# Multiplying the prompt's softmax rows by their inverse sums on VectorE instead of GpSimd

## The edit

The 64 products (16 in each head group) leave GpSimd's queue. VectorE makes each one right behind the reciprocal that it needs, and signals the same semaphore to TensorE.

```diff
-                for i, (_, _, blk) in enumerate(PROMPT):
-                    n = ITEMS.index(PROMPT[i])
-                    at = stat_of(n)
-                    pool.reg_mov(units, g * NI + (n + 1))
-                    pool.wait_ge(set_up, SETUPS)
-                    pool.wait_ge(inv_sums_set, units)
-                    row = probs[:, i % DEEP, 0:(blk + 1) * P]
-                    nc.gpsimd.tensor_scalar(row, row, inv_sums[:, at:at + 1], None, ALU.mult).then_inc(scaled, 1)
...
                     dve.wait_ge(probs_set, g * NI + (i + 1))
                     nc.vector.reciprocal(inv_sums[:, at:at + 1], sums[:, at:at + 1]).then_inc(inv_sums_set, 1)
+                    if ITEMS[i][0] == "prompt":
+                        row = probs[:, PROMPT.index(ITEMS[i]) % DEEP, 0:(ITEMS[i][2] + 1) * P]
+                        dve.wait_ge(inv_sums_set, g * NI + (i + 1))
+                        nc.vector.tensor_scalar(row, row, inv_sums[:, at:at + 1], None, ALU.mult).then_inc(scaled, 1)
```

## The computation

```python
def mla_attend(q_nope, q_rope, k_nope, k_rope, v, mask):
    s = (jnp.einsum('bqhd,bkhd->bhqk', q_nope, k_nope, preferred_element_type=jnp.float32)
         + jnp.einsum('bqhr,bkr->bhqk', q_rope, k_rope, preferred_element_type=jnp.float32)) * ATTN_SCALE
    if mask is not None:
        s = jnp.where(mask, s, NEG_INF)
    p = jax.nn.softmax(s, axis=-1).astype(v.dtype)
    return jnp.einsum('bhqk,bkhd->bqhd', p, v)
```

## Where the time went without the edit

| | us |
|---|---|
| median of 3 runs | 1505.07 (1504.78 to 1507.0) |
| the profiled execution, its own time | 1505.77 |
| its span in the trace | 1504.0 |
| TensorE busy | 1474.6 (98%) |
| VectorE busy | 799.6 (53%) |
| GpSimd busy | 765.8 (51%) |
| 904 to 934 us (30.00 us): TensorE, VectorE, ScalarE, GpSimd busy | 29.64, 12.81, 14.27, 13.01 |
| 934 to 971.5 us (37.50 us): the same | 34.66, 24.42, 31.17, 27.03 |

### Profiler output for the unedited kernel

One profiled execution on the slowest core, in us unless ns is written; L12 is line 12 of the kernel. 1 busy time (PEld: TensorE's weight loads), 2 busy tenths in 40 slices (PEclk: granted clock), 3 DMA queues, 4 the chain that ended last, 5 costly groups with the idle time before them and its releaser, 6 DMA issues.

```text
span 1504.0 us, 29170 instructions
## 1 busy us (share of the span) xinstructions
PE 1474.6 (98%) x10552; PEld 1384.2 (92%) x10552; DVE 799.6 (53%) x1417; ACT 629.3 (42%) x1248; POOL 765.8 (51%) x517
## 2 busy tenths in 40 slices
PE   9999999999999999999999999999999999999998
PEld 7789999999999999999996767686999999999998
DVE  6005716755654636537856464655446636456365
ACT  4413200123434434335447575767225435344342
POOL 7454455453463453644776464847433544535534
PEclk9999999999999999999999999999999999999999
DMA  7222242222232131331433010101121241412312
GB/s 233 86 82 82 60 121 72 68 84 62 66 115 82 60 122 42 121 102 57 142 112 97 2 57 1 56 0 56 43 71 58 84 127 43 139 56 84 112 56 91
DMA packets 36384, 120.32 MB, mean 80 GB/s; under 512 B 6040, under 2 KB 6744, under 8 KB 36064
## 3 DMA queue, kind: packets, MB, share of 16 engines
q1 hardware_dynamic: 30240, 109.20, 23.4%
q10 hardware_dynamic: 6080, 10.28, 2.2%
HBM read 115.91 MB, written 3.55 MB: 79 GB/s over the span
## 4 chain that ended last, share of the span: by engine, by line
PE 48%; ACT 2%; DVE 1%; issue 1%; ACTq 0%; DVEq 0%
PE ps L673 8%; PE ps L675 8%; PE ps L674 8%; PE ps L809 5%; PE ps L811 5%; PE ps L810 5%; PE ps L1065 2%; PE ps L905 2%; PE ps L1015 1%; PE ps L1029 1%; PE ps L910 1%; PE ps L1018 1%; ACT kT L1897 1%; PE ps L994 1%; DVE lat L1437 1%
## 5 line engine op out<-in xcount | busy, mean ns | idle before, releaser
L673 PE MATMUL ps<-h_hi,w_hi 128*128 128x288 f32 x1280 | 380.6, 297 | 0.0
L674 PE MATMUL ps<-h_lo,w_hi 128*128 128x288 f32 x1280 | 377.6, 295 | 0.0
L675 PE MATMUL ps<-h_hi,w_lo 128*128 128x288 f32 x1280 | 376.3, 294 | 0.0
L604 POOL TENSOR_TENSOR w_lo<-raw,w_hi 128x512 fp32r<-128x512 f32 x128 | 173.4, 1364 | 220.3 <-ACT w_hi L1725 220.0
L809 PE MATMUL ps<-op_hi,w_hi 128*128 128x288 f32 x896 | 266.3, 297 | 4.3 <-DVE x L1351 4.2
L810 PE MATMUL ps<-op_lo,w_hi 128*128 128x288 f32 x896 | 265.0, 296 | 0.0
L811 PE MATMUL ps<-op_hi,w_lo 128*128 128x288 f32 x896 | 264.2, 295 | 0.0
L675 PEld LDWEIGHTS ps<-h_hi,w_lo 128*128 128x128 f32 x1280 | 241.1, 188 | 0.0
L673 PEld LDWEIGHTS ps<-h_hi,w_hi 128*128 128x128 f32 x1280 | 239.8, 187 | 1.2
L674 PEld LDWEIGHTS ps<-h_lo,w_hi 128*128 128x128 f32 x1280 | 240.3, 188 | 0.0
L595 POOL TENSOR_TENSOR w_lo<-raw,w_hi 128x1024 fp32r<-128x1024 f32 x60 | 145.3, 2426 | 183.9 <-ACT w_hi L1717 183.9
(11 more groups left out here) (195 smaller groups left out, 2777.9 us busy)
## 6 DMA issues: line engine op xcount, KB each, us to landing
raw<-stream SPq DMA_DIRECT2D x206, 512.0 KB, 3.6
out_x<-x ACTq DMA_DIRECT2D x8, 288.0 KB, 2.5
x<-xt SPq DMA_DIRECT2D x4, 288.0 KB, 5.9
x<-xt ACTq DMA_DIRECT2D x4, 288.0 KB, 8.9
raw<-stream ACTq DMA_DIRECT2D x2, 512.0 KB, 6.9
b_bc<-bs ACTq DMA_DIRECT2D x2, 512.0 KB, 6.1
cache_raw<-cache_ct ACTq DMA_DIRECT2D x1, 1024.0 KB, 5.6
v_out<-sgu_grow ACTq DMA_DIRECT2D x1, 512.0 KB, 5.0
```

What stands on the lines that cost most here:

```text
L604: nc.gpsimd.tensor_tensor(block_of(w_lo, b), factor(i, b), block_of(w_hi, b).bitcast(F32), ALU.subtract).then_inc(split_lo, 1)
L673: nc.tensor.matmul(out, l_hi, r_hi, start=first, stop=False)
L674: nc.tensor.matmul(out, l_hi, r_lo, start=False, stop=False)
L675: return nc.tensor.matmul(out, l_lo, r_hi, start=False, stop=last)
```

## Expected

The prediction took TensorE, busy for 98% of the span, to bound the kernel. Head cost, tail gain and steady part summed to 3 - 1.4 + 1 = +2.6 us, giving 1507.7 us, range 1503.0 to 1513.0.

## Timing with the edit

The kernel needs nearly the same time, 0.17% less.

| | before | after |
|---|---|---|
| median | 1505.88 us (18 runs, 1503.78 to 1508.86) | 1503.11 us (18 runs, 1500.87 to 1506.80) |
| ratio, 95% interval | | 0.9983 [0.9975, 0.9991] |
| the profiled execution, its own time | 1505.77 us | 1501.38 us |
| its span | 1504.0 us | 1499.5 us |

The change makes the kernel 2.8 us faster (1505.88 - 1503.11), where 2.6 us slower was forecast. Part of the 4.5 us between the two spans lies outside the change: 1.5 us of it in the first 40 us of the program, ahead of anything that differs.

A forecast was written before the change was run, and what follows sets the result against it.

The forecast's parts named there:

- Nowhere the last thing that TensorE waits for, except at the end of a head group: In the attention, GpSimd's products were taken to hold up TensorE only at the end of each head group.
- The gain at the tail: At each head group's end, VectorE gives back about 0.35 us that TensorE lost to GpSimd's last two products; 1.4 us in four.
- The cost at the head: At each group's head, three products ahead of the maximum of the sample scores cost about 0.75 us, 3 us in four.
- The steady part: Between head and tail of the groups, copies and maxima standing behind a product on VectorE add 1 us.
- At most 31 us: VectorE's time for all 64 products, estimated at 0.28 to 0.69 us each, 8 us in each head group.
- The other way that the forecast named: Products at half the estimate hide between reciprocals, leaving only the tail's gain: 1502.0 us; faster by over 0.2% had chance 0.08.

## Review

### Why the prediction was wrong

The forecast was 2.6 us slower, as a cost of 3 us at the heads of the four groups, a gain of 1.4 us at their tails and a loss of 1 us in between. The chip was 2.8 us faster, 1505.88 to 1503.11 us, ratio 0.9983 [0.9975, 0.9991].

**The main cause.** In each head group TensorE waited for three of GpSimd's sixteen products. One was the fourth, whose exponential comes late, right behind those of the sample scores (at 968.54 us in the third group before), so that its product ended only 0.10 us ahead of its transpose. The others were the last two, which GpSimd made in series while TensorE had little other work left. With only these three on VectorE TensorE's stretch around the fourth, from the score ahead of its transpose to the product with the values, fell from 1.19 to 0.54 us. The one at the tail, from the transposes of the last sample row to the last piece's product with the values, fell from 2.90 to 2.31 us. Both are as with the whole change, and the kernel took 0.9977 [0.9965, 0.9989] of the time before. With only the ten between them on VectorE it took 0.9998 [0.9988, 1.0007], and those stretches stayed.

**"Nowhere the last thing that TensorE waits for, except at the end of a head group": the step that failed.** The forecast took GpSimd's products to hold TensorE up at the tail of a group alone. The gain at the fourth product was missing from its sum: 0.65 us in a head where TensorE's granted clock was 2.4 GHz through the sample scores (full clock), and 0.47 us or more where it was 1.2 GHz for some or all of them (half clock), some 2 us over four groups. The listing of waits had named no wait on GpSimd's product, because it put this one down as "issue", with 0.20 us of idle time ahead of the transpose. What tells it is the row's own way, by start times: in the third group before, its reciprocal started at 969.15, its product at 969.48, and its transpose at 970.50 us. From the reciprocal's start to the product's end it was 1.25 us with GpSimd, which had been idle for 4.38 us ahead of the product, and is 0.55 us with VectorE. So the wait was this one product's own time, not GpSimd's load: with only the first three products off GpSimd the stretch stayed at 1.20 us. All waits of the transposes of prompt rows under the name "issue" came to 1.9 us in 9 places before, and the trace after has none.

**The gain at the tail was undersized.** 0.35 us per group was read from the idle time ahead of two transposes. It measured 0.59 us: the first of the two late transposes comes 0.41 us sooner behind the sample row's (0.80 to 0.39 us), and the second 0.20 us sooner behind the first (1.54 to 1.34 us). The idle time shown ahead of an instruction, 0.25 us at the first of the two in the last group and none at the second, was less than what it was late: the profile models the ends of pipelined matmuls. That is 2.4 us in four groups (4 x 0.59) where 1.4 us were put down.

**The cost at the head came out near its size in part by luck, and not in four groups.** Three products ahead of the maximum of the sample scores were to cost 0.75 us. In the second to fourth groups, in heads at full clock, it was 0.66 to 0.72 us, with the whole change as with these three products alone. But 0.3 us of that is a hold that the forecast did not have: there the first product took 0.58 to 0.66 us, as GpSimd was still at a subtraction. In the first group, where that subtraction was over, it took 0.29 us, and the cost was 0.39 us (1.74 against 1.35 us in a kernel that leaves these three on GpSimd). In a head at half clock it was nothing: in the last group after, TensorE was still making the sample scores (7.12 us) when VectorE had done the products, and VectorE then idled 0.72 us for them before the maximum. So the term is at most some 2.5 us (0.39 + 3 x 0.7), with four heads at full clock, and was 0.66 us in the profiled execution after, where only one was.

**The steady part lost nothing.** 1 us was put down for copies and maxima that stand behind a product. Between the fourth row and the tail TensorE needed 17.87 us before and after, with all products on VectorE, with ten, with three and with none; a single group of the kernel with ten took 18.23 us, and its tail was 0.35 us shorter. So work of 0.28 to 0.50 us in a queue that was busy for 12.8 of 30 us was absorbed there; that the scores that run three rows ahead hide it is the likely reason.

**The products were cheaper than estimated.** At most 31 us were estimated, from a copy out of PSUM of 0.69 us for 512 columns; 25.6 us were measured, 0.49 us for a row of 512. The Trainium skill, page "VectorE: DVE Perf Modes", section "The perf-mode tier table (the rule you actually need)", has a copy of an fp32 tensor, or its product by a scalar, at twice the pace when its source is in SBUF; under it, "Why PSUM operands drop a tier" has fp32 from PSUM at the single pace. By that rule, the trace agrees: 128 columns more cost 0.067 us in the products (0.420 to 0.487 us) and 0.133 us in the copies out of PSUM (0.555 us for 384 columns to 0.688 us).

**The other way that the forecast named.** It had the products run in half the estimated time and hide between the reciprocals, so that only the tail's gain is left, and put the end at 1502.0 us; by its own gain of 1.4 us that would be 1503.7 us (1505.07 - 1.4). That 1503.11 us was measured does not speak for it: the products took 0.29 to 0.49 us, they did cost at full clock, and half of the gain is at the fourth product, which it did not have.

The sum with the measured terms, each against a head at the same clock, for the profiled execution after: 0.66 us lost in one head, about 2.2 us gained at the four fourth products (0.61 + 0.65 + 0.47 + 0.47) and 2.4 us at the tails, 3.9 us in all. For a second traced execution of the whole change, with three heads at full clock: about 1.75 us lost (0.39 + 0.70 + 0.66), 2.6 and 2.4 us gained, 3.2 us in all. Whole head groups bear the terms out: from the start of the first sample score to that of the last piece's product with the values, a later group at full clock took 31.32 and 31.34 us before and 30.75 us after, and one with its sample scores at half clock throughout took 33.07 us before and 32.05 and 32.08 us after. The medians give 2.8 us; what the clock has to do with the rest is told in the last section.

### What to carry to other kernels

When work moves between engines that both lie off the path, the time changes only where the moved instruction is the last link ahead of the engine that bounds the kernel: look for the first and last rounds of a pipelined loop, where nothing runs ahead, and follow each row from its producer to its reader by start times, as the listing of waits may call such a wait "issue". Here three products of sixteen brought all of the gain in TensorE's stretches and three others all of the cost, so the choice is best made per instruction. A wait that is hidden at one granted clock can stand open at the other: compare heads at equal clock.

### What was not expected of the hardware

**A product on VectorE waited out GpSimd's subtraction.** The first product of the second group's head, 128x128, took 0.60 us in the trace after, where the next one of the same shape took 0.28 us. GpSimd's timeline has in that place:

```profile
887.75 2.35 POOL L582 TENSOR_TENSOR w_lo<-raw,w_hi 128x1024 fp32r<-128x1024 f32 x1
```

It ends at 890.10 us, and VectorE's product, begun at 889.59 us, ends at 890.19 us. The Trainium skill, page "SBUF — State Buffer", section "Who interferes with whom", says that VectorE in its two-port modes and GpSimd take one pair of ports in turns, and that "the other **fully blocks**". By that, the trace agrees: the excess is 0.32 us (0.60 - 0.28), about half of the 0.67 us that the head pays.

The first groups' heads show the other case. In the second trace of the whole change that head was at full clock, and GpSimd's subtraction had ended at 824.30 us, ahead of the product (GpSimd's line, then VectorE's):

```profile
821.96 2.34 POOL L582 TENSOR_TENSOR w_lo<-raw,w_hi 128x1024 fp32r<-128x1024 f32 x1
...
826.07 0.28 DVE L1552 TENSOR_SCALAR probs<-probs,inv_sums 128x128 f32<-128x128 f32 x1
```

So it is in all three traces of kernels that have this product on VectorE: in the three first heads, with the subtraction over, it took 0.28 to 0.29 us, and in the nine others, begun during the subtraction, 0.58 to 0.66 us, ending 0.08 to 0.09 us behind it. No run moved the subtraction itself.

**The same head runs at either clock.** In the trace after, the mean granted clock was 1.00 of 2.4 GHz in the second head and 0.62, partly at 1.2 GHz, in the third (the windows' columns are the length, the busy times of the engines, the clock, and the DMA share with its GB/s):

```profile
885.00:892.00 7.00, 5.52 (x36) 2.85 (x37) 4.00 (x13) 5.03 (x15) 5.02 (x3) 1.00 0.54 156
953.00:962.00 9.00, 7.95 (x31) 2.91 (x30) 4.05 (x13) 5.71 (x15) 4.00 (x3) 0.62 0.41 122
```

The sample scores took 3.94 us in a head at full clock and 7.12 us in the last head of the same trace, behind the same idle times of TensorE (0.77, not shown here, and 0.93 us, for the copies of the keys):

```profile
887.64 3.94 PE L1019 MATMUL ps<-kT,qT 96*64 96x512 f32 x24 [0.93 <-ACT kT L1891]
```

```profile
1022.93 7.12 PE L1019 MATMUL ps<-kT,qT 96*64 96x512 f32 x24 [0.93 <-ACT kT L1891]
```

Which head falls differs from execution to execution. Of 18 executions of the whole change 6 had a mean clock of 0.989 to 0.992 and took 1504.02 to 1506.80 us; the other 12, at 0.993 and above, took 1500.87 to 1503.43 us. None of 31 executions of the kernel before was below 0.993, and none of the ten each with the first three products or with the ten middle ones on VectorE. Such executions came only with the kernels in which TensorE no longer waits for the fourth and the last two products: 3 of 10 with these three alone, and 5 of 10 with all but the first three. In the executions at 0.993 and above the medians were 1501.87 us with the whole change, 1501.29 with the three and 1499.43 with all but the first three, against 1505.97 before; as they are picked by their clock, they may flatter the change. That the clock gives part of the gain back in these executions is what the times suggest; no trace of one was taken, so where and why stays open.
